# Two heads at a time, with the value product transposed, in both attentions of a two-layer kernel

### Which function is being tuned?

```python
logits = q @ k.T * 64 ** -0.5 + mask          # per head, 256 x 256, causal by tiles of 128
probs = jax.nn.softmax(logits, axis=-1)
out = probs @ v                               # per head, 256 x 64
mix = jnp.concatenate([moba_out, ret_out], axis=-1)
x = x + mix @ w_out                           # first layer
merged = gate_a * (o_a @ w_proj_a) + gate_b * (o_b @ w_proj_b)   # second layer
```

### What does the change do?

Both attentions take two heads in a tick. The scores of a pair alternate between the two heads, which lie on the two row halves. p is multiplied by the reciprocal of its row sum in SBUF before it is turned (`scale_p`), the six tiles of a pair are turned together, and the value product has v as the stationary side and the turned p as the moving one: its output is already transposed, with the two heads on the two column halves of the array. ScalarE and VectorE split that output straight from its bank into high and low parts (`heads_hi`, `heads_lo`). The storing by tokens and the turning back (`mix_turn` of these heads) are gone. The index scores of the second layer alternate their halves too. The core of the diff, TensorE first:

```diff
-            def scores(n, q3, k3, kf):
...
+            def pair_scores(n, q3, k3, kf):
+
+                f = n % HEADS // 2
+                if n:
+                    pe.wait_ge(sem("negated_ready"), 2 * n)
                 for t in range(NT):
-                    ins = mm(bank[4 + n % 2][:, t * P:t * P + (t + 1) * P], q3[at:at + HD, f, t * P:(t + 1) * P],
-                             k3[at:at + HD, kf(f), 0:(t + 1) * P], start=True, stop=True)
+                    for odd in range(2):
+                        own = slice(HD * odd, HD * odd + HD)
+                        ins = mm(bank[4 + odd][:, t * P:t * P + (t + 1) * P], q3[own, f, t * P:(t + 1) * P],
+                                 k3[own, kf(f), 0:(t + 1) * P], start=True, stop=True)
+                        if t:
+                            ins.then_inc(sem("scores_ready"), 1)
...
+            def turn_p(i):
+
+                pe.wait_ge(sem("p_scaled"), 4 * (i + 1))
+                if i % HEAD_PAIRS:
+                    pe.wait_ge(sem("pt_ready"), 2 * i)
+                if i % HEAD_PAIRS >= 2:
+
+                    pe.wait_ge(sem("mix_lo_done"), heads_merged(i - 2))
+                for j in range(6):
+                    ins = nc.tensor.transpose(bank[6 + j // 4][:, j % 4 * P:(j % 4 + 1) * P], moba_p[:, j * P:(j + 1) * P], ident)
                 ins.then_inc(sem("p_turned"), 1)
...
-                mm(o[:, 384:448], pt[:, 0:P], v3[:, 0, at:at + HD], start=True, stop=True)
-                mm(o[:, 448:512], pt[:, P:2 * P], v3[:, 0, at:at + HD], start=True, stop=False)
-                mm(o[:, 448:512], pt[:, 2 * P:384], v3[:, 1, at:at + HD], start=False, stop=True)\
-                    .then_inc(sem("head_out"), 1)
+            def head_out(i, v3, at):
+
+                pe.wait_ge(sem("pt_ready"), 2 * i + 2)
+                if i % HEAD_PAIRS:
+                    pe.wait_ge(sem("mix_lo_done"), heads_merged(i - 1))
+                for t, part, start in ((0, 0, True), (0, 1, True), (1, 2, False)):
+                    for odd in range(2):
+                        ins = mm(bank[7][HD * odd:HD * odd + HD, S + (part > 0) * P:S + (part > 0) * P + P],
+                                 v3[:, t, at[odd]:at[odd] + HD], moba_pt[:, (3 * odd + part) * P:(3 * odd + part + 1) * P],
+                                 start=start, stop=part != 1, skip_group_check=True)
+                ins.then_inc(sem("head_out"), 1)
...
-                    mix_turn(0)
...
-                    mix_turn(4)
```

VectorE and ScalarE:

```diff
-            def store_head(n, at):
...
+            def scale_p(n):
+
+                dve.wait_ge(sem("p_ready"), 2 * n + 2)
                 i = 2 * (n % HEADS)
                 link(V.reciprocal(stat[:, 48 + i:50 + i], stat[:, 48 + i:50 + i]))
...
+                for t, part in ((0, p[:, 0:P]), (1, p[:, P:384])):
+                    V.tensor_scalar(part, part, stat[:, 48 + i + t:49 + i + t], None, ALU.mult).then_inc(sem("p_scaled"), 1)
+
+            def heads_lo(i):
+
+                dve.wait_ge(sem("mix_hi_done"), heads_merged(i))
+                V.tensor_tensor(g_lo[:, i, :], bank[7][:, S:512], g_hi[:, i, :].bitcast(F32), ALU.subtract)\
+                    .then_inc(sem("mix_lo_done"), 1)
+
+            def head_pair(slot, i0, mask):
+
+                i = i0 + slot
+                if slot < HEAD_PAIRS:
+                    for n in (2 * i, 2 * i + 1):
+                        negate(n, lambda t: mask(n % HEADS, t))
+                    scale_p(2 * i)
+                    scale_p(2 * i + 1)
+                if slot >= 2:
+                    heads_lo(i - 2)
...
+            def p_turned_copy(i):
+
+                act_e.wait_ge(sem("p_turned"), i + 1)
+                if i:
+
+                    act_e.wait_ge(sem("head_out"), i)
+                nc.scalar.copy(moba_pt[:, 0:512], bank[6][:, :]).then_inc(sem("pt_ready"), 1)
+                nc.scalar.copy(moba_pt[:, 512:768], bank[7][:, 0:S]).then_inc(sem("pt_ready"), 1)
+
+            def heads_hi(i):
+
+                act_e.wait_ge(sem("head_out"), i + 1)
+                nc.scalar.copy(g_hi[:, i, :], bank[7][:, S:512]).then_inc(sem("mix_hi_done"), 1)
+
+            def head_pair(slot, i0):
+
+                i = i0 + slot
+                if slot < HEAD_PAIRS:
+                    exp(2 * i)
+                if 1 <= slot <= HEAD_PAIRS:
+                    p_turned_copy(i - 1)
+                if slot < HEAD_PAIRS:
+                    exp(2 * i + 1)
+                if slot >= 2:
+                    heads_hi(i - 2)
```

More of the change, by code:

```diff
@@ L212, with mix_turns, heads_merged @@
 DELTA_START = 2 * (HEAD_TICK + HEAD_PAIRS + 3) - 1
+def mix_turns(n):
+    return n // 2 - 1 if n < 8 else n // 2 - 3
+def heads_merged(i):
+    return i + 1 if i < HEAD_PAIRS else HEAD_PAIRS + i + 1
 def turned_bank(n, k):
@@ L685, in exp, with mix_hi @@
                                          accum_out=stat[:, 48 + i:49 + i]).then_inc(sem("p_ready"), 1)
[L687 to L693, removed]
+            def p_turned_copy(i):
[17 more added lines that the diff above has]
+                    heads_hi(i - 2)
+            def mix_hi(k, n, gain=None):
+                act_e.wait_ge(sem("mix_turned"), mix_turns(n))
+                src = bank[4 + k // 2][:, (k % 2) * S:(k % 2 + 1) * S]
+                nc.scalar.activation(g_hi[:, k, :], src, ACT.Copy, scale=1.0 if gain is None else gain)\
+                    .then_inc(sem("mix_hi_done"), 1)
             prepare_root()
@@ L708, in _ @@
                 tick = q - 4 * B_RQ
-                if 1 <= tick <= HEADS:
-                    p_turned_copy(tick - 1)
+                if 0 <= tick < HEAD_PAIRS + 2:
+                    head_pair(tick, 0)
                 hi(q + LEAD)
[L712 to L722, removed]
             for t in range(NT):
@@ L997, in _ @@
                 pairs = tick - HEAD_TICK
-                for n in (2 * pairs - 2, 2 * pairs - 1):
-                    if 0 <= n < HEADS:
-                        p_turned_copy(HEADS + n)
                 if pairs == 0:
                     silu2(0, aq, (0,))
-                for n in (2 * pairs, 2 * pairs + 1):
-                    if 0 <= n < HEADS:
-                        exp(HEADS + n)
+                if 0 <= pairs < HEAD_PAIRS + 2:
+                    head_pair(pairs, HEAD_PAIRS)
                 delta_slot(2 * tick, delta_step)
@@ L1023, in _ @@
                     root()
-                if tick == HEAD_TICK + HEAD_PAIRS + 2:
-                    for k in range(4, 8):
-                        mix_hi(k, 4 + k)
                 if tick >= 28 and tick % 4 == 0 and tick < 44:
@@ L1284, in norm_turn_tile @@
                         ins.then_inc(sem("norm_turned" if t else "first_turned"), 1)
-            def scores(n, q3, k3, kf):
-                f, at = n % HEADS // 2, HD * (n % 2)
-                if n >= 2:
-                    pe.wait_ge(sem("negated_ready"), 2 * (n - 1))
+            def pair_scores(n, q3, k3, kf):
+                f = n % HEADS // 2
+                if n:
+                    pe.wait_ge(sem("negated_ready"), 2 * n)
                 for t in range(NT):
-                    ins = mm(bank[4 + n % 2][:, t * P:t * P + (t + 1) * P], q3[at:at + HD, f, t * P:(t + 1) * P],
-                             k3[at:at + HD, kf(f), 0:(t + 1) * P], start=True, stop=True)
-                ins.then_inc(sem("scores_ready"), 1)
@@ L1297, in turn_p @@
[L1297 to L1304, removed]
-                ins.then_inc(sem("p_turned"), 1)
[L1307 to L1311, removed]
-                mm(o[:, 384:448], pt[:, 0:P], v3[:, 0, at:at + HD], start=True, stop=True)
-                mm(o[:, 448:512], pt[:, P:2 * P], v3[:, 0, at:at + HD], start=True, stop=False)
-                mm(o[:, 448:512], pt[:, 2 * P:384], v3[:, 1, at:at + HD], start=False, stop=True)\
-                    .then_inc(sem("head_out"), 1)
+                    for odd in range(2):
[4 more added lines that the diff above has]
+                            ins.then_inc(sem("scores_ready"), 1)
@@ L1317, in ret_scores @@
             def ret_scores(h):
-                if h == 0:
-                    pe.wait_ge(sem("negated_ready"), 2 * HEADS)
-                elif h >= 2:
+                if h >= 2:
                     pe.wait_ge(sem("ret_s_ready"), 2 * (h - 1))
@@ L1330, in ret_out @@
                 if h == 0:
-                    pe.wait_ge(sem("head_stored"), 2 * HEADS)
+                    pe.wait_ge(sem("mix_lo_done"), heads_merged(HEAD_PAIRS - 1))
                     await_read(5)
@@ L1362, in beside_first @@
                     await_read(1)
[L1363 to L1366, removed]
                 if tick == 2:
                     await_read(2)
-                if 2 <= tick < HEADS + 2:
-                    head_out(tick - 2, mv, HD * (tick - 2))
+                if tick < HEAD_PAIRS:
+                    pair_scores(2 * tick, mq, mk, lambda f: f)
+                if 1 <= tick <= HEAD_PAIRS:
+                    turn_p(tick - 1)
```

(56 more changed lines are left out.)

### What does the profiler show before the change?

The page is one execution under the profiler, slowest core; times in us unless marked ns, Lnnn a source line. Parts: engine busy times, 40 slices in busy tenths (PEclk is TensorE's granted clock), DMA queues, the critical chain, the costliest instruction groups (busy, mean ns, idle before and its releaser), DMA issues.

```text
span 872.1 us, 16377 instructions
## 1 busy us (share of the span) xinstructions
PE 849.6 (97%) x6325; PEld 757.3 (87%) x6325; DVE 491.6 (56%) x994; ACT 470.7 (54%) x745; POOL 474.2 (54%) x372
## 2 busy tenths in 40 slices
PE   9999999999999999899999999999999999999995
PEld 7989888999999998679998998999889888888883
DVE  3723254682322426642397835444557699999983
ACT  5454253634544555863448432234445577878763
POOL 5985846889989887676754433355779000000000
PEclk9999999999999999999999999999999999999998
DMA  8553424446655454443442212232454689999931
GB/s 324 212 189 133 152 97 169 173 166 200 216 178 197 170 193 145 146 151 139 145 145 99 98 50 98 75 118 101 159 177 153 258 314 345 351 386 345 364 139 48
DMA packets 23565, 159.60 MB, mean 183 GB/s; under 512 B 3008, under 2 KB 3536, under 8 KB 4816
## 3 DMA queue, kind: packets, MB, share of 16 engines
q1 hardware_dynamic: 21456, 154.67, 49.5%
q10 hardware_dynamic: 2048, 4.07, 1.3%
HBM read 157.68 MB, written 1.05 MB: 182 GB/s over the span
## 4 chain that ended last, share of the span: by engine, by line
PE 88%; DVE 7%; ACT 2%; issue 1%; DMA 1%; POOL 1%; SPq 0%; DVEq 0%; ACTq 0%
PE bank L1148 72%; PE bank L1691 3%; PE bank L1903 1%; PE bank L1293 1%; PE bank L2020 1%; DMA raw<-weights_dram 1%; PE bank L1342 1%; DVE work L2456 1%; DVE bank L2516 1%; POOL w_lo L589 1%; PE bank L1246 1%; PE bank L1536 1%; PE bank L1304 1%; DVE best L2515 0%; PE bank L1720 0%
## 5 line engine op out<-in xcount | busy, mean ns | idle before, releaser
L589 POOL TENSOR_TENSOR w_lo<-raw,w_hi 128x512 fp32r<-128x512 f32 x368 | 474.0, 1326 | 200.0 <-ACT w_hi L630 199.8
L1148 PE MATMUL bank<-h_hi,w_hi 128*128 128x256 f32 x864 | 251.8, 291 | 1.9 <-DVE h_lo L2119 1.4
L1148 PE MATMUL bank<-h_lo,w_hi 128*128 128x256 f32 x864 | 244.3, 283 | 0.0
L1148 PE MATMUL bank<-h_hi,w_lo 128*128 128x256 f32 x864 | 244.2, 283 | 0.0
L630 ACT ACTIVATE w_hi<-raw 128x1024 fp32r<-128x1024 f32 x184 | 188.4, 1058 | 75.4 <-PE bank L1148 40.9
L1148 PEld LDWEIGHTS bank<-h_hi,w_hi 128*128 128x128 f32 x864 | 165.3, 191 | 7.8 <-issue 2.4
L1148 PEld LDWEIGHTS bank<-h_lo,w_hi 128*128 128x128 f32 x864 | 165.4, 191 | 1.1 <-issue 0.7
L1148 PEld LDWEIGHTS bank<-h_hi,w_lo 128*128 128x128 f32 x864 | 165.4, 191 | 0.0
L1148 PE MATMUL bank<-w_hi,g_hi 128*128 128x512 f32 x208 | 81.7, 393 | 0.0
L1148 PE MATMUL bank<-w_hi,g_lo 128*128 128x512 f32 x208 | 81.1, 390 | 0.0
L1148 PE MATMUL bank<-w_lo,g_hi 128*128 128x512 f32 x208 | 81.0, 390 | 0.0
(11 more groups left out here) (403 smaller groups left out, 1383.7 us busy)
## 6 DMA issues: line engine op xcount, KB each, us to landing
raw<-weights_dram SPq DMA_DIRECT2D x119, 1024.0 KB, 4.8
spare<-weights_dram SPq DMA_DIRECT2D x18, 1024.0 KB, 5.2
tok<-weights_dram SPq DMA_DIRECT2D x9, 1024.0 KB, 4.9
x_sb<-x_dram SPq DMA_DIRECT2D x2, 512.0 KB, 4.4
work<-final_norm_dram ACTq DMA_DIRECT2D x2, 512.0 KB, 4.9
work<-constants_dram ACTq DMA_DIRECT2D x1, 640.0 KB, 5.5
con<-constants_dram ACTq DMA_DIRECT2D x1, 584.0 KB, 4.1
out_dram<-tok SPq DMA_DIRECT2D x1, 512.0 KB, 2.7
```

Of the source, the lines that this page charges most:

```text
L589: ins = nc.gpsimd.tensor_tensor(w_lo[:, part], raw[:, part], w_hi[:, part].bitcast(F32), ALU.subtract)
L1148: ins = mm(dst, a, b, start=start and n == 0, stop=stop and n == 2, skip_group_check=True)
```

### How fast was the old version?

| what | before |
|---|---|
| median of 3 runs | 873.94 us (873.64 to 874.82) |
| profiled execution: its time, its span | 874.23 us, 872.1 us |
| PE busy | 849.6 us, 97% |
| PE weight loads busy | 757.3 us, 87% |
| DVE busy | 491.6 us, 56% |
| ACT busy | 470.7 us, 54% |
| POOL busy | 474.2 us, 54% |
| granted TensorE clock, mean | 0.995 |
| chain that ended last | PE 88%, DVE 7%, ACT 2% |

### What was predicted before the run?

TensorE, busy 97% of the span, was taken as the bound. Savings of 12 us less about 5 us of waits gave a net gain of about 7 us: 867 us, 8 in 10 between 861 and 873.

### Did it help?

Run time went up by 0.9%.

The changed kernel takes 881.61 us (median of 10 runs, 880.96 to 892.07) against 874.2 us before, measured beside it: a ratio of 1.009, 95% interval 1.0057 to 1.0124. It is slower by 0.9%, where 867 us had been predicted. The profiled execution took 881.84 us, with a span of 880.0 us.

What follows compares the result with a forecast made beforehand.

Steps and rivals of the forecast that it cites:

- TensorE's saving: Both layers' attention on TensorE: paired scores, value product, dropped transposes and fewer weight-stream interruptions together save 12 us.
- paired scores: First layer: pairing heads lets the two row halves overlap, saving 4 x 0.85 = 3.4 us.
- the value product on column halves: Transposed value product, two heads on column halves: about 115 ns instead of 230 ns per product, 48 times, saving 5.5 us.
- transposes no longer needed: Sixteen transposes of the finished output go, at 0.137 us each: 2.2 us saved.
- fewer interruptions: Four fewer interruptions of the weight stream at roughly 0.2 us each: 0.8 us saved.
- the price of the longer chain: TensorE waits 0.5 us per step in the first layer and 1 us in the second, about 5 us in all.
- that loop: Single buffer of a pair's p: turn, negate, exponentials, copy and scaling take about 6 us against a step of about 5.4.
- The rival named beforehand: VectorE, blocked until exponentials end, falls 3 to 4 us behind per second-layer step: about 877 us; slower given 0.12.

### Why was the prediction wrong?

- **The main cause.** The change puts two steps into VectorE's fixed order on which TensorE then waits: the division of p, which now stands between the exponentials and the turning, and the low part of a pair's output, which waits for ScalarE. With the division left out the kernel took 873.0 us, with the low part of one pair of the second layer moved behind VectorE's other work 876.6 us, with both 866.75 us, against 881.6 us for the change and 874.2 us before. The two steps, with the clock that fell after them, cost 14.9 us; without them the change gains 7.4 us. TensorE's waits in the second layer were 1.04 us before, 9.79 us after and 1.53 us with both edits. The division was left out and not put back behind TensorE, so its place and its length are priced together.
- **TensorE's saving was of the right kind and a fifth too large.** The forecast said 12 us: 3.4 for paired scores, 5.5 for the value product on column halves, 2.2 for transposes no longer needed, 0.8 for fewer interruptions. The trace shows 0.86 us for the scores of two heads against 0.85 for one (3.4 us saved), 0.81 us for a pair's value product against 1.38 (4.6 us over eight pairs, at 0.135 us a product where 0.115 had been taken) and two times 0.8 us of transposes gone: 9.6 us. In the first layer, without the division, the stretch falls from 75.41 to 69.20 us, 6.2 us; the 0.8 us for interruptions was not seen.
- **The step that failed is the price of the longer chain.** It was put at 5 us in all. One pair has to pass turning, mask, exponentials, copy and scaling before the next can use the buffer of p; that loop was reckoned at about 6 us against about 5.4 us of TensorE's work per pair, which gave half a microsecond of wait per pair in the first layer and one in the second. In the first layer that was too little but of the right order: 3.2 us of waits, of which 2.37 us stood before the first pair's turning and none before the third's. In the second the extra waits were 8.75 us, and about 6.0 us more went to the clock, which the forecast left out.
- **What the loop left out.** It counted the scaling at its undisturbed length, and for VectorE's other work only half a microsecond more per pair in the second layer. In the first layer the scalings of the first pair took 2.05 and 2.38 us instead of 0.55, while GpSimd ran nine low parts of weights without a pause, and TensorE's first turning waited 2.37 us. The Trainium skill says in "SBUF — State Buffer", section "Who interferes with whom", that VectorE shares its second port pair with GpSimd, that a scalar operation such as this one can take that pair, and that whoever issues first holds it for the whole instruction. The lengths in this trace agree. In the second layer VectorE stood idle for 4.50 us at the low part of the third pair, and the norm that TensorE needed came behind it: TensorE waited 4.70 us. Moving that low part alone cut this wait to 0.55 us, though the last pair's value product then waited 2.45 us for it.
- **The rival named beforehand was the right kind.** The forecast's strongest way to a slower kernel was that VectorE, held in each step until the exponentials end, falls behind in the second layer, at 877 us. It gave slower a chance of 0.12. What held VectorE longest there was not the exponentials, though, for which it stood at most 1.5 us at a time, but the wait for ScalarE's high part (4.50 us). The actual time is 4.6 us above the 877. The clock, which that scenario left out too, is about as much: when throw-away products filled TensorE's waits, the clock stayed up in the second layer, its stretch shrank by 4.5 us and the kernel took 879.15 us.
- **The exponentials were not the limit.** Without the division only 0.3 us of wait was left before any turning in the second layer, with the single buffer of p unchanged.

### What carries over to other kernels?

A division moved from the end of a softmax to its middle took VectorE nearly as long as before (0.55 us a head instead of 0.48, when undisturbed, though over 384 columns instead of 128), but it moves from behind TensorE to ahead of it: price it as a link of the chain, at the length it has when the engine beside it is busy. On an engine that works in order, a step that must wait for another engine holds up all that is queued behind it, so put it behind whatever others already wait for. When a change makes a nearly always busy TensorE idle, look at its clock too: here 8.75 us of added waits cost about 4.5 us more through it.

### What did the runs show that was not expected?

- The half rate is not tied to long waits alone. After the change it came at 475 and 492 us, after waits of 1.91, 1.40 and 0.77 us and during one of 4.70 us, and filling TensorE's waits with throw-away products removed both. But with the division left out it still fell at 469 us, and with the low part moved as well at 468 us, after nothing longer than 0.33 us in that attention, shortly after products with only two moving columns (16 records in 1.92 us). The same products before the change, at 473.70 us, were followed by no fall. And between the two layers' attentions the same two waits, 0.77 and 1.57 us, were followed by 3.4 us at half rate before the change (at 368 us) and by none after it. What decides there stays open, so part of what the clock cost or gave back may be chance.
- VectorE's delta masks of 0.41 us took 1.50 and 1.51 us at 484.21 and 485.63 us, while GpSimd worked, and added 2.2 us to the chain that ended in TensorE's 4.70 us wait. Before the change all eight took 0.41 or 0.42 us: seven fell into a pause of GpSimd (478.28 to 481.29 us), the last began 0.05 us behind it.
- Alternating two heads' scores by row halves product by product took 0.86 us for two heads, no less than one head after the other.
